# Two weight roundings and one key transposition moved in a gated linear recurrence block on eight cores

### What is the reference?

```python
p = rmsnorm(x, pre_norm_w) @ w_in            # split into lru_x, lru_gate, q, f_raw, v, hgrn_gate
xc = causal_depthwise_conv(lru_x, conv_w, conv_b)
r = sigmoid(xc @ w_a + b_a); i = sigmoid(xc @ w_x + b_x)        # four blocks of 256 channels
a = exp(-8 * r * softplus(-lam)); u = sqrt(1 - a*a) * (i * xc)
y_lru = scan(h = a*h + u) * silu(lru_gate)
f = lb + (1 - lb) * sigmoid(f_raw)
o = hgrn2(silu(q), 1 - f, v, log f)          # eight heads; state_t = f_t * state + k_t v_t^T; o_t = q_t state_t
y_hgrn = rmsnorm(o, per head) * silu(hgrn_gate)
out = x + rmsnorm(concat(y_lru, y_hgrn) @ w_out, post_norm_w)
```

### What was edited?

ScalarE rounds entry 14 between the two sigmoids of `lru_gates(7)` instead of at the end of block 2, and entry 17 before it waits for the transposed query gate instead of after the copy. TensorE transposes the keys of head 6 (the seventh) ahead of `quarter(10)` instead of behind it. No instruction is added or removed.

```diff
                     lru_gates(2 * b)
-                    lru_gates(2 * b + 1, not last)
+                    lru_gates(2 * b + 1, True)
...
                         high_part()
                         high_part()
-                        if b == NB - 2:
-                            high_part()
...
                         high_part()
                         keys_by_token(2 * p + 1)
                     if p == 0:
+                        high_part()
                         act.wait_ge(gate_transposed, 1)
                         A(QO[:], mix[0][:], ACT.Copy).then_inc(queries_ready, 1)
-                        high_part()
...
                 state(5, st0, (state_read, 5))
                 values(6, [0, 1])
+                keys_t(6, (keys_by_token_ready, 6))
                 quarter(10)
-                keys_t(6, (keys_by_token_ready, 6))
                 values(6, [2, 3])
```

### What did one profiled run look like?

One profiled execution on the slowest core, in us unless ns is written; L12 is line 12 of the kernel. 1 busy time (PEld: TensorE's weight loads), 2 busy tenths in 40 slices (PEclk: granted clock), 3 DMA queues, 4 the chain that ended last, 5 costly groups with the idle time before them and its releaser, 6 DMA issues.

```text
span 439.1 us, 5800 instructions; the slowest of 8 cores (433.7 to 439.1 us)
## 1 busy us (share of the span) xinstructions
PE 418.4 (95%) x2452; PEld 367.6 (84%) x2452; DVE 245.4 (56%) x225; ACT 244.8 (56%) x224; POOL 184.9 (42%) x108
## 2 busy tenths in 40 slices
PE   6989999999999999899999599999999999899994
PEld 5766888888888999788999488999888989899783
DVE  1697876579679667029641014511154272989952
ACT  4694265984992990699441425723156465468531
POOL 2203268784776579276590840443604423000000
PEclk9998999999999999999999799999999999999999
DMA  6932212202122122211202250220411301954301
GB/s 170 315 142 96 96 23 102 80 39 97 48 96 97 48 97 96 97 28 69 97 0 98 96 193 0 96 98 0 143 51 56 137 1 58 333 185 182 106 0 48
DMA packets 7608, 41.83 MB, mean 95 GB/s; under 512 B 1184, under 2 KB 1696, under 8 KB 4128
## 3 DMA queue, kind: packets, MB, share of 16 engines
q1 hardware_dynamic: 7440, 41.47, 27.3%
q10 hardware_dynamic: 144, 0.00, 0.0%
HBM read 40.95 MB, written 0.52 MB: 94 GB/s over the span
## 4 chain that ended last, share of the span: by engine, by line
PE 84%; DVE 4%; DMA 3%; ACT 3%; issue 3%; SPq 2%; POOL 1%; DVEq 0%; ACTq 0%
PE prod L1204 33%; PE prod L1214 18%; PE mix L1256 10%; PE mix L1214 7%; PE prod L1397 4%; DMA TH<-xT 3%; PE mix L1204 2%; PE mix L1281 2%; PE prod L1392 2%; DVE HS L901 1%; PE mix L1294 1%; PE mix L1272 1%; POOL lo L379 1%; PE prod L1144 1%; PE prod L1281 1%
## 5 line engine op out<-in xcount | busy, mean ns | idle before, releaser
L379 POOL TENSOR_TENSOR lo<-raw,hi 128x2048 fp32r<-128x2048 f32 x14 | 66.3, 4740 | 85.2 <-ACT hi L501 85.2
L1204 PE MATMUL prod<-xh,hi 128*128 128x512 f32 x208 | 82.5, 397 | 4.7 <-POOL lo L379 4.7
L1204 PE MATMUL prod<-xl,hi 128*128 128x512 f32 x208 | 82.0, 394 | 0.0
L1204 PE MATMUL prod<-xh,lo 128*128 128x512 f32 x208 | 81.9, 394 | 0.0
L1214 PE MATMUL prod<-hi,xh 128*128 128x256 f32 x256 | 73.3, 286 | 0.0
L1214 PE MATMUL prod<-hi,xl 128*128 128x256 f32 x256 | 72.5, 283 | 0.0
L1214 PE MATMUL prod<-lo,xh 128*128 128x256 f32 x256 | 72.5, 283 | 0.0
L501 ACT ACTIVATE hi<-raw 128x2048 fp32r<-128x2048 f32 x23 | 43.8, 1903 | 29.4 <-DMA raw<-pairs 17.5
L1204 PEld LDWEIGHTS prod<-xh,hi 128*128 128x128 f32 x208 | 39.8, 191 | 13.0 <-issue 4.9
L1214 PEld LDWEIGHTS prod<-hi,xh 128*128 128x128 f32 x256 | 49.1, 192 | 0.1
L1214 PEld LDWEIGHTS prod<-hi,xl 128*128 128x128 f32 x256 | 49.2, 192 | 0.0
(11 more groups left out here) (222 smaller groups left out, 858.2 us busy)
## 6 DMA issues: line engine op xcount, KB each, us to landing
raw<-pairs SPq DMA_DIRECT2D x23, 1024.0 KB, 5.0
WO<-w_out SPq DMA_DIRECT2D x4, 2048.0 KB, 10.3
raw<-gates SPq DMA_DIRECT2D x4, 512.0 KB, 3.7
XC<-xT SPq DMA_DIRECT2D x3, 512.0 KB, 14.2
I<-xT SPq DMA_DIRECT2D x2, 512.0 KB, 12.0
raw<-pairs SPq DMA_DIRECT2D x2, 256.0 KB, 6.6
R<-xT SPq DMA_DIRECT2D x2, 256.0 KB, 5.9
R<-xT SPq DMA_DIRECT2D x1, 512.0 KB, 6.8
```

What stands on the lines that cost most here:

```text
L379: TT(lo[s][:], pair_view(raw[e % RAWS]), hi[s][:], ALU.subtract).then_inc(w_low_pool, 1)
L1204: ins = M(bank(g)[:, half * HALF:(half + 1) * HALF], w[:, i % 2, k], u[:, half, k], start=(first and k == 0), stop=(last and k == KD - 1))
```

### How fast was the old version?

| | us |
|---|---|
| median of 3 runs | 439.2 (439.04 to 462.92) |
| the profiled execution's own time | 440.83 |
| span of its slowest core, core 6 | 439.1 |
| spans of the eight cores | 433.7 to 439.1 |
| TensorE busy on core 6 | 418.4 (95%) |
| VectorE, ScalarE, GpSimd busy | 245.4, 244.8, 184.9 |

### Faster or slower?

The edit saved 2.4% of the run time.

| | before | after |
|---|---|---|
| median | 439.12 us (4 runs, one of them 462.92) | 428.62 us (4 runs) |
| ratio | | 0.9762, interval 0.9748 to 0.9775 |
| profiled execution, span of its slowest core | 440.83, 439.1 (core 6) | 429.13, 427.4 (core 7) |

The forecast was 427.5 us in a range of 426.0 to 431.5. The median fell by 10.5 us where 11.7 were forecast; from profiled span to profiled span it is 11.7.

A forecast was written before the change was run, and what follows sets the result against it. TensorE's queue of matrix products was taken to bound the kernel, with waits in three places. Gates 1.5, slab 7.4 and keys 2.8 us summed to 11.7 off the 439.1 us span: 427.5 us as a median, range 426.0 to 431.5.

The forecast's parts named there:

- What bounds the kernel: TensorE is busy 95% of the span, one queue of matrix products; reordering wins only where that queue stands still.
- The gates, 1.5 us: Block 3's gates: without entry 14's rounding in front, TensorE's wait for ScalarE's first sigmoid goes, gaining 1.5 us.
- The slab, 7.4 us: Slab pair behind the query gate's transposition: 4.7 us of waiting for entry 17's low part and 2.7 of slow clock go.
- the rival of 4.7 us alone: Same slab: the clock falls all the same, so only the 4.7 us stand is gained; no chance of its own given.
- The keys, 2.8 us: Last two heads: the `LF` wait with refill, 2.1 us, and two score level waits, 0.6 us together, go; between 1.9 and 2.9.
- The sum: Whole kernel: 1.5 + 7.4 + 2.8 = 11.7 us off core 6's 439.1 us span, 427.5 us as a median.
- What was costed at nothing: Entry 14's rounding between the last tile's sigmoids: 0.3 us shows on ScalarE, price 0 on TensorE's path.
- the 0.76 us of cover: V pair 1's low part ends at 210.88, the own-token product ahead of its reader at 211.64; 0.3 would be used.
- nothing would wait behind 390 us: Tail: nothing frees up or blocks; copies, lows and loads start from TensorE's own events and move with it.
- a wait that core 6 does not have: Sign of being wrong: in the profile after, another core shows a wait that core 6 does not have.
- The rivals: Clock or follower keeps part (12%, 430.2); last wait only moves (8%, 430.3); entry 17's load late (4%, 434.9); slower (3%, 449.1).

The follow-up runs named there:

- one series: Gates, slab and keys edits each alone in the kernel before, again on another chip: 438.66, 432.82 and 435.81 us; kernel before 438.96.
- the first series: Gates, slab and keys edits each alone in the kernel before, first runs: ratio 1.0006, 438.18 us, 443.62 us; kernel before 446.91.
- the repeat: The changed kernel itself measured once more, beside two variants of it, against the kernel before: 429.2 us, ratio 0.9745.
- the longer sigmoid: Changed kernel with the first sigmoid of the last tile computed three times over: 431.39 us, beside 429.2 for the changed kernel.
- the first four experiments: Gates, slab, keys edits each alone, then entry 17's low part shared between VectorE and GpSimd (444.86 us), each on the kernel before (446.91 us).

### Why was the prediction right, and where its terms were off?

**What bounds the kernel**: right. TensorE's queue, with three places of waiting; with these gone it is busy 97%.

**The gates, 1.5 us: mis-sized as a term of the median.** The step that failed is the sum's: "The seven other cores are at most as long, and wait for the same 4.7 and 1.9 us; where one does not have the 1.3, its span is shorter to begin with". The row is right: 12.45 us on core 6 before, 10.91 on every core after. But the median is of the slowest core of each run, and the wait stood on four cores of eight in the profiled run (1.3, 0.9, 0.8 and 0.5 us); the slowest of another run need not have it at 1.3 us, and where it goes on one core another becomes the slowest. The cause of the difference is in ScalarE's row of the kernel before on core 1, to be held against the first of the earlier trace rows:
```profile
171.57 1.92 ACT L501 ACTIVATE hi<-raw 128x2048 fp32r<-128x2048 f32 x1 [9.44 <-DMA raw<-pairs]
```
The load was issued at 166.55 on core 1 and at 169.88 on core 6, on both 4.5 us before TensorE's first gate matmul of block 3 (171.07 and 174.40); it landed after 5.0 us on the one and 6.9 on the other. At 5 us the rounding ends in time for the sigmoid. Alone the edit gave 0.3 to 0.6 us, 0.9 to 1.2 less than its term.

**The slab, 7.4 us: the mechanism right, the size for one core.** The stand of 4.7 us and the slow clock went together, as the experiment with this edit alone shows; the rival of 4.7 us alone is out by the ratio's interval (5.5 to 6.9 us). The 7.4 us of the term lie above that interval too. The clock's part differs by core: the slab pair took 24.48 us on core 6 and 23.36 to 24.87 on the eight, 24.17 in the mean, so it is 1.6 to 3.1 us, 2.4 in the mean. With 4.7 us for the stand that makes 7.1 us for the mean core, where 6.9 were measured on the eight cores of one series and 7.7 on cores 0 to 3 of the other, and 6.1 to 6.2 for the slowest. Why the slowest core gains 0.7 us less than the mean was not isolated; spans in those runs scatter by 1.4 to 1.5 us from core to core, and the median of this edit rests on three runs.

**The keys, 2.8 us: right, and a little small.** 3.2 us were measured, and 3.5 on cores 0 to 3 of the first series. The term was drawn up for a core without a fall of the clock behind the 1.9 us wait; cores 1, 2, 3 and 7 of the profiled run had one (core 7's clock was 0.66 from 374 to 378 us), and the text put such cores only into its range. Just these four cores had no level waits to lose. On the others the two level waits went with it, as forecast, since VectorE's chain moved by more than TensorE's.

**The sum: 1.2 us too high.** By the medians of the single edits the gates and the slab gave 2.5 us less than their terms and the keys 0.4 more; the three together gave 0.9 more than the single ones summed. In the repeat (11.2 us) the forecast was only 0.5 too high. So the two mis-sized terms are known, but their shares in the 1.2 us are not.

**What was costed at nothing**: right but for 0.2 us. No queue that a rounding was moved past became late; the longer sigmoid showed that the 0.76 us of cover was real and of that size. Of that cover 0.3 us had been forecast to be used, and 0.14 were. That nothing would wait behind 390 us did not hold on core 2, where TensorE stood for 0.2 us at 403 us; the prediction had named a wait that core 6 does not have as a sign of being wrong. It is on a core that was not the slowest.

**The rivals.** None took place in a size that counts. The denser kernel's clock was 1.00 on all cores from 38 us until its products ended in the profiled run. The rule of the Trainium skill, "TensorE: Matmul & The Clock Gate", "Seeing it yourself", would have it lower under such a load, before and after; in that run it was not.

The agreement of the two spans, 427.4 forecast and measured, is partly luck: the profiled execution of before was 1.7 us over the median, and on another core than the one that was slowest after.

### What carries over to other kernels?

In a kernel that one engine bounds, list that engine's waits and ask of each what the releasing engine did before it. Two of these waits, and one found later, came from ScalarE standing idle, for a load or for another engine, with the wanted work queued behind. The fourth came from TensorE itself, which took another product ahead of the transposition that the releasing chain stood for. Price such a wait with what follows it, for here the slow clock behind a 4.7 us stand cost half as much again (2.4 us in the mean). Where the metric is the slowest of several cores, take each term on every core before summing: a wait of one core in one execution is not a term of the median.

### What did the hardware show that was not expected?

The clock fell behind a 1.9 us wait on some cores and not on others, in one execution: windows of cores 1 and 7 between 370 and 378 us show 0.78 and 0.66, those of core 6 1.00 throughout. Why is not known; nothing here isolates it. A stand shortened from 4.7 to 3.6 us still lost it: the slab pair took 23.6 to 24.6 us on the eight cores.

In the first four experiments cores 6 and 7 had stretches at a granted clock of 0.81. In the run with the gates edit alone, core 6:
```profile
160.00:170.00 10.00, 10.00 (x77) 9.99 (x77) 7.61 (x4) 7.09 (x6) 8.91 (x3) 0.82 0.00 0
170.00:199.00 29.00, 29.00 (x153) 25.00 (x152) 7.71 (x7) 18.01 (x16) 18.43 (x8) 1.00 0.29 105
```
TensorE was busy throughout both. Core 7 shows 0.82 in the first window too, cores 4 and 5 0.90. The rule of the Trainium skill in "TensorE: Matmul & The Clock Gate", "Seeing it yourself", is that a die's cores are throttled together once three of them run dense matmuls, while the load lasts. The execution of the keys edit with 0.80 to 0.81 on cores 4 to 7 agrees with it. The stretches here agree in part, since they came on cores of one die at once; but from 20 to 33 us cores 6 and 7 had 0.82 and cores 4 and 5 1.00, they came and went within 10 us while the load lasted, and with the same load the profiled run of the changed kernel had none of them.

Of two subtractions side by side, the one that starts later is slowed in these rows. GpSimd's 128 x 1024 low part took 3.40 us when it began 0.05 us behind VectorE's, which kept its 1.23. Elsewhere in the same run GpSimd began first and kept its 2.40, and VectorE's, of the same size, took 3.01:
```profile
114.50 2.40 POOL L291 TENSOR_TENSOR lo<-raw,hi 128x1024 fp32r<-128x1024 f32 x1
114.97 3.01 DVE L890 TENSOR_TENSOR xcl<-XC,xch 128x1024 fp32r<-128x1024 f32 x1 [2.70 <-ACT xch L514]
```
The Trainium skill, "GPSIMD Engine Reference", "1. Specifications", has GpSimd's SBUF interfaces shared with VectorE, with contention when a VectorE instruction reads two SBUF inputs; these rows agree.
